# Expert rows returned to tokens by permutation turns into a turned sum, folded back once per layer

## The chip, the cores and the metric

The kernel runs on one core of a Trainium2 chip. Times are device microseconds of one execution. The core has TensorE (PE; its weight loads are listed as PEld), VectorE (DVE), ScalarE (ACT), GpSimd (POOL) and SyncE (SP), which starts the weight transfers. Everything is float32.

## The reference, cut to what matters

Four layers follow one another. Each has a token mixer of its own kind and then a mixture of experts; 128 context tokens and 128 latent tokens ("streams" 0 and 1) go through the same weights. The change lies in the expert part alone:

```python
def hier_moe(h, w_gr, b_gr, w_er, b_er, w_gate, w_up, w_down):     # 16 experts, two chosen per token
    t = h.reshape(-1, D_MODEL)                                     # 256 tokens x 1024
    ...
    combine = jnp.einsum('tk,tke->te', w, sel)                     # weight of each expert for each token
    hg = jnp.einsum('td,edf->tef', t, w_gate)
    hu = jnp.einsum('td,edf->tef', t, w_up)
    act = jax.nn.silu(hg) * hu * combine[:, :, None].astype(t.dtype)
    return jnp.einsum('tef,efd->td', act, w_down).reshape(h.shape)
```

The result is multiplied by a per-stream gate row (`gate[:, 1, s, :]`, 1024 wide) and added to the residual `hid`.

## The kernel before, in words

The 16 experts are worked through in eight pairs, x = 0 to 7 (`LAST` is 7). Each expert has 64 slots, so a pair fills the 128 partitions. For a pair, TensorE

- turns the tokens into slots (`gather`: 16 turns of 128x128, by the one-hot matrix `onehot` of tokens and slots; eight for each half t of the model dimension, four of them for each stream),
- turns the one-hot matrix with the routing weights in it (`turned_weights`), which ScalarE copies to `ghT`,
- makes the gate product and the up product (`pair_rows`, L1199), and, after VectorE's activation (L2175), the down product in two halves (`down_product`, L1243), with the activation turns of the next pair (L1222) between the halves,
- and brings the rows back to tokens (`scatter`, L1268): four products of 128x512 with `ghT`, two for each stream. A float32 product is two passes, listed as two matmuls; a turn (`nc.tensor.transpose`, a matmul in transpose mode) is one.

Before `scatter`, ScalarE copies the down product out of PSUM banks 6 and 7 (`y_evicted`, L1618). After it, VectorE multiplies each of the four results by the gate (L2184) and adds it to `hid` (L2188). In the last pair VectorE gates the rows first (L2247), and one add for each quarter follows (L2256).

TensorE's order in iteration x is written out by hand: gate product of x, up product of x, down product of x - 1, first half of the gather of x + 1, scatter of x - 1, second half of the gather of x + 1. In iteration 7 nothing is left to gather. There a branch stands between the scatter of pair 6 and the last down product: each engine reads a flag, whether any expert had more than 64 tokens in a layer (L1332 to L1339 on TensorE), and the other path signals a few semaphores and goes on. Then come the last down product and the last scatter.

Weights arrive in 2 MB loads, two for each of a pair's three matrices, in one fixed order on SP's queue into eight rooms. A load is started when the product that used its room before is done. The order is G, U of pair x, then D of pair x - 1, so the last loads of a layer are D of pairs 6 and 7. Next behind them are the loads of the next layer.

Of the kernel before, what the change touches and what calls it, by code (L numbers as in the profile page):

```python
# [19 lines left out]
ALU = mybir.AluOpType  # L20
# [3 lines left out]
P = 128  # L24
D = 1024
DC = D // P
S = 2
# [135 lines left out]
def build(nc, a, o):  # L163

    ctx = ExitStack()
    with ctx:
# [62 lines left out]
        ghT = carve(1536, 3, T)  # L229
        ysb = carve(2304, 1, D)  # L230
        ygated = [ysb, carve(4352, 1, D)]
# [4 lines left out]
        vactT = adarow[:, :].rearrange("p (c n) -> p c n", c=FF // P)  # L236
# [125 lines left out]
        out_scaled, out_added = sem("out_scaled"), sem("out_added")  # L362

# [36 lines left out]
        def row_bank(x, i):  # L400

            return {LAST - 1: (4, 5, 0, 1), LAST: (2, 3, 4, 5)}.get(x, (6, 7, 1, 2))[i]
# [228 lines left out]
        def _(pe):  # L631
# [200 lines left out]
            for n, l in enumerate(LAYERS):  # L832
# [331 lines left out]
                def gather(x, t):  # L1164

                    pe.wait_ge(onehot_ready, PAIRS * n + x + 1)
                    for s in range(S):
# [10 lines left out]
                    if t:  # L1178
                        turned_weights(x)
# [30 lines left out]
                def up_product(x):  # L1210
                    pe.wait_ge(act_ready, PAIRS * n + x)
                    if x >= 2:
                        pe.wait_ge(out_scaled, 4 * (PAIRS * n + x - 2) + 3)
                    pair_rows(x, "U", 1)

                def act_transposes(x):
                    pe.wait_ge(act_ready, PAIRS * n + x + 1)
                    pe.wait_ge(actT_ev, PAIRS * n + x)
                    if x >= 2:
                        pe.wait_ge(out_scaled, 4 * (PAIRS * n + x - 2) + 4)  # L1220
# [30 lines left out]
                def scatter(x):  # L1251

                    G = PAIRS * n + x
                    if x < LAST:
                        pe.wait_ge(y_ev, LAST * n + x + 1)
                    pe.wait_ge(gt_ev, G + 1)
                    pe.wait_ge(actT_ev, min(G + 2, PAIRS * (n + 1)))
                    if x >= LAST - 1:
                        pe.wait_ge(xg_ev, 2 * PAIRS * (n + 1))
                        pe.wait_ge(xg_merged, MERGES * (n + 1))  # L1260
                    if x:
                        pe.wait_ge(out_scaled, 4 * G)
                    for i in range(4):
                        s, j = divmod(i, 2)
                        if x == LAST:
                            pe.wait_ge(out_scaled, 4 * G + i + 1)
                        rows = ygated[s if x == LAST else 0]
                        nc.tensor.matmul(ps[row_bank(x, i)][:, :], ghT[:, x % 3, s * P:(s + 1) * P], rows[:, 0, j * SLOT_COLS:(j + 1) * SLOT_COLS],  # L1268
                                         start=True, stop=True).then_inc(out_mm, 1)

                def spilled():

                    pe.wait_ge(actT_ev, PAIRS * n + LAST + 1)
                    pe.wait_ge(y_ev, LAST * n + LAST)
                    pe.wait_ge(out_scaled, 4 * (PAIRS * n + LAST))
# [37 lines left out]
                for x in range(PAIRS):  # L1313
                    gate_product(x)
                    up_product(x)
                    if x:
# [5 lines left out]
                        scatter(x - 1)  # L1322
# [5 lines left out]
                    if x < LAST:  # L1328
                        gather(x + 1, 1)
# [11 lines left out]
                scatter(LAST)  # L1341
# [3 lines left out]
        def _(act):  # L1345
# [74 lines left out]
            for n, l in enumerate(LAYERS):  # L1420
# [175 lines left out]
                def weights_copied(x):  # L1596

                    act.wait_ge(gt_mm, PAIRS * n + x + 1)
                    A(ghT[:, x % 3, :], ps[3][:, 0:T], ACT.Copy).then_inc(gt_ev, 1)
# [37 lines left out]
                for x in range(PAIRS):  # L1637
# [7 lines left out]
                    if x:  # L1645
                        y_evicted(x - 1)
                        if x < LAST:
                            gathered(x + 1, 0)
# [15 lines left out]
        def _(dve):  # L1664
# [274 lines left out]
            def build_onehot(n, x):  # L1939
# [6 lines left out]
                link(V.tensor_tensor(onehot[:, :, :], slots, of_pair(slot_of), ALU.is_equal))  # L1946
# [388 lines left out]
```

## Time and profile before

| | |
|---|---|
| median of 3 runs | 1766.18 us (1766.02 to 1768.72) |
| the profiled execution | 1765.88 us, of which the traced span is 1764.1 us |
| TensorE, weight loads, VectorE, ScalarE busy | 1668.9, 834.1, 604.7, 370.3 us |
| moved | 614.06 MB, mean 348 GB/s |

The span is a sequence of four mixers and four expert stages. An engine's busy time is an average over all of them; the slices of the span, the chain of waits (followed back from the end of the program) and the idle times of single instructions tell what holds in a stage. Matmuls are pipelined: the duration of one is longer than the distance to the next, so costs are taken from distances.

### The profile page before, as it was taken

The page shows a single profiled execution, that of the slowest core. Times are in us where ns is not written, and L with a number is a line of the kernel's source. Part 1 is how long each engine was busy: PE and PEld are TensorE (multiplying, and loading weights), DVE is VectorE, ACT ScalarE, POOL GpSimd, SP SyncE. Part 2 cuts the span into 40 slices and gives each one's busy share as a digit, 9 for nine tenths or more (in the row PEclk, how much of TensorE's full clock was granted, in tenths as well). Part 3 has the DMA queues.
Part 4 walks back from the last instruction along what each step waited for, and adds up shares of the span by engine and source line. Part 5 has one row for each costly group of instructions (what it writes and reads, how often), then busy time and mean ns, then how long its engine had stood idle before and what let it go on. Part 6 is the DMA issues. An engine that isn't in the chain of part 4 may idle for free.

```text
span 1764.1 us, 20205 instructions
## 1 busy us (share of the span) xinstructions
PE 1668.9 (95%) x8226; PEld 834.1 (47%) x8226; DVE 604.7 (34%) x1327; ACT 370.3 (21%) x737; POOL 98.9 (6%) x156
## 2 busy tenths in 40 slices
PE   5999999999999999999999999989999999999997
PEld 2443333367544333334774433334787654433332
DVE  1142323300533323130076332314333894422333
ACT  2031111110432101021202211103222662311111
POOL 0000000000000000000000000000000971000000
PEclk9999999999999999999999999999999999999999
DMA  9999999987859999998746999999774584799995
GB/s 391 376 424 426 426 427 423 409 321 284 317 213 427 424 425 426 424 380 307 286 158 251 428 424 425 427 424 334 309 262 143 157 281 171 293 409 426 426 424 213
DMA packets 98705, 614.06 MB, mean 348 GB/s; under 512 B 8144, under 2 KB 8416, under 8 KB 52400
## 3 DMA queue, kind: packets, MB, share of 16 engines
q1 hardware_dynamic: 91952, 586.78, 81.6%
q0 software_dynamic: 6656, 25.91, 4.7%
q8 instruction: 70, 1.15, 0.3%
q14 instruction: 27, 0.22, 0.0%
HBM read 608.34 MB, written 4.33 MB: 347 GB/s over the span
## 4 chain that ended last, share of the span: by engine, by line
PE 72%; DMA 15%; DVE 7%; ACT 4%; issue 2%; SPq 0%; POOL 0%; DVEq 0%; ACTq 0%; POOLq 0%
PE psum L1199 20%; PE psum L639 13%; PE psum L1243 11%; PE psum L646 10%; DMA acc<-in_moe_w_down 7%; PE psum L1268 5%; PE psum L740 4%; DMA ring<-in_moe_w_down 3%; PE psum L677 2%; DMA ring<-in_moe_w_up 2%; DMA ring<-in_ada_w 1%; ACT arena L1618 1%; PE psum L1176 1%; DVE arena L2114 1%; ACT arena L1566 1%
## 5 line engine op out<-in xcount | busy, mean ns | idle before, releaser
L1199 PE MATMUL psum<-ring,arena 128*64 128x512 f32 x1152 | 254.2, 597 | 3.9 <-DMA ring<-in_moe_w_up 3.9
L639 PE MATMUL psum<-at,ring 128*128 128x256 f32 x1024 | 225.4, 382 | 4.3 <-ACT at L1404 3.4
L639 PEld LDWEIGHTS psum<-at,ring 128*128 128x128 f32 x1024 | 194.9, 191 | 32.5 <-ACT at L1404 3.5
L646 PE MATMUL psum<-ring,at 128*128 128x512 f32 (+1 forms) x416 | 172.4, 569 | 0.4 <-DVE at L2023 0.4
L1199 PEld LDWEIGHTS psum<-ring,arena 128*64 128x64 f32 x1152 | 81.8, 138 | 161.3 <-issue 161.3
L2175 DVE TENSOR_TENSOR arena<-arena,psum 128x512 f32<-128x512 f32 x32 | 33.6, 1051 | 360.3 <-PE psum L1199 360.3
L1199 PE MATMUL psum<-arena 128*64 128x512 f32 x512 | 142.6, 594 | 0.0
L1243 PE MATMUL psum<-arena 128*64 128x512 f32 x448 | 117.1, 600 | 13.2 <-DMA acc<-in_moe_w_down 7.7
L1268 PE MATMUL psum<-arena 128*128 128x512 f32 x256 | 118.3, 605 | 10.5 <-ACT arena L1618 4.5
L646 PEld LDWEIGHTS psum<-ring,at 128*128 128x128 f32 x416 | 75.2, 190 | 85.9 <-issue 83.5
L1957 DVE COPY_PREDICATED arena<-of_late,psum 128x512 f32<-128x512 int32 x56 | 40.8, 728 | 208.5 <-ACT arena L1611 206.9
L740 PE MATMUL psum<-ring,condT 128*32 128x512 f32 x768 | 92.4, 616 | 7.3 <-DMA ring<-in_ada_w 6.7
L1243 PE MATMUL psum<-ring,arena 128*64 128x512 f32 x384 | 87.2, 596 | 4.8 <-DMA ring<-in_moe_w_down 4.8
L2184 DVE TENSOR_TENSOR outtmp<-psum,gate 128x512 f32<-128x512 f32 x112 | 76.1, 680 | 45.3 <-PE psum L1268 45.3
L1199 PEld LDWEIGHTS psum<-arena 128*64 128x64 f32 x512 | 44.1, 137 | 86.5 <-issue 86.5
L1644 ACT ACTIVATE arena<-psum 128x512 f32<-128x512 f32 x32 | 19.1, 597 | 311.6 <-PE psum L1222 311.6
L2188 DVE TENSOR_TENSOR hid<-hid,outtmp 128x512 f32<-128x512 f32 x112 | 77.5, 692 | 3.9
L1268 PEld LDWEIGHTS psum<-arena 128*128 128x128 f32 x256 | 46.0, 189 | 69.1 <-issue 51.9
L1243 PEld LDWEIGHTS psum<-arena 128*64 128x64 f32 x448 | 35.7, 137 | 85.7 <-issue 85.7
L1176 PEld LDWEIGHTS psum<-arena,xn 128*128 128x128 f32 x448 | 50.1, 142 | 34.9 <-issue 33.8
L2087 DVE SCALAR_TENSOR_TENSOR arena<-psum,vecs,arena 128x254 f32<-128x254 f32 (+1 forms) x96 | 44.5, 479 | 52.4 <-ACT arena L1509 50.1
L1640 ACT ACTIVATE arena<-psum 128x512 f32<-128x512 f32 x32 | 19.1, 597 | 205.3 <-PE psum L1199 205.3
(327 smaller groups left out, 1890.5 us busy)
## 6 DMA issues: line engine op xcount, KB each, us to landing
ring<-in_ada_w SPq DMA_DIRECT2D x48, 2048.0 KB, 13.8
ring<-in_moe_w_gate SPq DMA_DIRECT2D x40, 2048.0 KB, 21.4
ring<-in_moe_w_up SPq DMA_DIRECT2D x32, 2048.0 KB, 19.6
ring<-in_moe_w_down SPq DMA_DIRECT2D x24, 2048.0 KB, 21.9
arena<-in_moe_w_down SPq DMA_DIRECT2D x24, 2048.0 KB, 26.3
arena<-in_moe_w_up SPq DMA_DIRECT2D x16, 2048.0 KB, 17.2
ring<-in_ssd_w_in SPq DMA_DIRECT2D x12, 2048.0 KB, 10.6
arena<-in_moe_w_gate SPq DMA_DIRECT2D x8, 2048.0 KB, 22.7
```

The costliest lines, as they stand in the source:

```text
L639: last = nc.tensor.matmul(dst, slot(k)[:, c, m * P:(m + 1) * P], src[:, c, :], start=(c == 0), stop=(c == nk - 1))
L646: last = nc.tensor.matmul(dst, src[:, c0 + c, s * P:(s + 1) * P], slot(k)[:, wc0 + c, 0:cols], start=(start and c == 0), stop=(stop and c ...
L677: last = nc.tensor.matmul(ps[b][:, :], rows[:, c, :], cols(c), start=(c == 0), stop=(c == DC - 1))
L740: last = nc.tensor.matmul(ps[7][32 * g:32 * g + 32, :], condp[:, 2 * q + c, :], slot_rows(k)[:, c, g * SLOT_COLS:(g + 1) * SLOT_COLS], sta ...
L1176: last = nc.tensor.transpose(bank(4 + s, 4, P)[:, cc, :], xn[:, s, c * P:(c + 1) * P], onehot[:, s, :])
L1199: last = nc.tensor.matmul(ps[b][e * CAP:(e + 1) * CAP, :], rows, block_rows[:, c, :], start=(h == 0 and c == 0), stop=(h == 1 and c == 3))
L1243: last = nc.tensor.matmul(ps[6 + j][e * CAP:(e + 1) * CAP, :], actT[:, x % 2, 2 * h + c, e * CAP:(e + 1) * CAP], rows[:, c, j * SLOT_COLS: ...
L1268: nc.tensor.matmul(ps[row_bank(x, i)][:, :], ghT[:, x % 3, s * P:(s + 1) * P], rows[:, 0, j * SLOT_COLS:(j + 1) * SLOT_COLS], start=True, ...
L1957: V.copy_predicated(xg[:, 4 * t:4 * t + 4, :], of_late[:, :, :].rearrange("p e j -> p (e j)").unsqueeze(1).to_broadcast([P, 4, P]), bank(5 ...
L2087: last = V.scalar_tensor_tensor(x[:, :, o0:o0 + w], src[:, :, i0:i0 + w], cw[:, tap * 32 + c:tap * 32 + c + 1], x[:, :, o0:o0 + w], ALU.mu ...
L2184: V.tensor_tensor(outtmp[:, j, :], ps[row_bank(x, i)][:, :], gate[:, 1, s, cols], ALU.mult).then_inc(out_scaled, 1)
L2188: V.tensor_tensor(hid[:, s, cols], hid[:, s, cols], outtmp[:, j, :], ALU.add).then_inc(out_added, 1)
```

## The change

Pairs 0 to 6 no longer give `hid` their rows directly. VectorE now takes the down product from PSUM and multiplies it by the gate row, once for each stream, into `y_rows` (`y_gated`; for pairs 1 to 6 the same instruction multiplies by the slot's routing weight). TensorE turns these rows, 128x128 at a time, with the turned one-hot matrix as the permutation: 16 turns a pair for pairs 1 to 6, and for pair 0, whose matrix still carries the weights, 16 products. The result is the transposed contribution; VectorE copies (pair 0) or adds (pairs 1 to 6) it to four `sums` in SBUF. The slot weights come from two small products per pair in `turned_weights`. In the last pair, between the two halves of the down product, 16 turns bring the sums back (`folded`) and VectorE adds them to `hid`. The last pair itself is scattered as before. `scatter` is split by stream and woven into the second half of the gather; the waits and PSUM banks follow. VectorE builds `onehot_w` in pair 7 (and pair 0) only.

```diff
+        y_rows = [ysb[:, 0, :], outtmp[:, :, :].rearrange("p j n -> p (j n)")]
...
+        sums = [mats[:, MAT_AT["dft_c"]:MAT_AT["seq_ns"] + 1, :].rearrange("p m n -> p (m n)"), gaterow[:, :], adarow[:, :],
+                dtw_flat[:, 512:1024]]
...
                     for s in range(S):
-                        last = nc.tensor.transpose(bank(3, S, P)[:, s, :], onehot_w[:, s, :], mat("ident"))
+                        turned = onehot if 0 < x < LAST else onehot_w
+                        last = nc.tensor.transpose(ps[3][:, s * P:(s + 1) * P], turned[:, s, :], mat("ident"))
+                    if 0 < x < LAST:
+                        for s in range(S):
+                            last = nc.tensor.matmul(ps[3][:, T + 2 * s:T + 2 * s + 2], onehot[:, s, :], perm[:, 6, s, x:x + 2],
+                                                    start=True, stop=True)
                     last.then_inc(gt_mm, 1)
...
                 def down_product(x, between=None):
                     pe.wait_ge(actT_ev, PAIRS * n + x + 1)
-                    pe.wait_ge(y_ev, LAST * n + x)
-                    if 2 <= x < LAST:
-                        pe.wait_ge(out_scaled, 4 * (PAIRS * n + x - 2) + 2)
+                    pe.wait_ge(y_ev, S * (LAST * n + x))
+                    if 1 <= x < LAST:
+                        pe.wait_ge(out_added, 4 * (LAST * n + x))
...
                     for h in range(2):
                         if h and x == LAST:
+                            folded()
                             arrive(k + 1)
...
-                def scatter(x):
+                def scatter(x, s):
 
                     G = PAIRS * n + x
-                    if x < LAST:
-                        pe.wait_ge(y_ev, LAST * n + x + 1)
+                    pe.wait_ge(y_ev, S * (LAST * n + x) + s + 1)
                     pe.wait_ge(gt_ev, G + 1)
...
+                    for h in range(2):
+                        dst = bank(row_bank(x, 2 * s + h), 4, P)
+                        for c in range(4):
+                            rows = y_rows[s][:, (4 * h + c) * P:(4 * h + c + 1) * P]
+                            to = ghT[:, x % 2, s * P:(s + 1) * P]
+                            if x:
+                                last = nc.tensor.transpose(dst[:, c, :], rows, to)
+                            else:
+                                last = nc.tensor.matmul(dst[:, c, :], rows, to, start=True, stop=True)
+                        last.then_inc(out_mm, 1)
+
+                def folded():
+
+                    pe.wait_ge(out_added, 4 * LAST * (n + 1))
+                    for i in range(4):
+                        for c in range(4):
+                            last = nc.tensor.transpose(bank(fold_bank(i), 4, P)[:, c, :], sums[i][:, c * P:(c + 1) * P], mat("ident"))
+                        last.then_inc(fold_mm, 1)
...
                         if x < LAST:
                             gather(x + 1, 0)
-                        scatter(x - 1)
+                        scatter(x - 1, 0)
+                        if x < LAST:
+                            gather(x + 1, 1, [0])
+                        scatter(x - 1, 1)
+                        if x < LAST:
+                            gather(x + 1, 1, [1])
...
                 down_product(LAST)
-                scatter(LAST)
+                scatter_last()
...
-                def y_evicted(x):
-
-                    act.wait_ge(slot_done, AT[n, f"D{x}.1"] + 1)
-                    A(ysb[:, 0, :].rearrange("p (j n) -> p j n", j=2), psum[:, 6:8, :], ACT.Copy).then_inc(y_ev, 1)
...
+                def y_gated(x):
+
+                    dve.wait_ge(slot_done, AT[n, f"D{x}.1"] + 1)
+                    dve.wait_ge(gt_ev, PAIRS * n + x + 1)
+                    rows = psum[:, 6:8, :].rearrange("p j n -> p (j n)")
+                    for s in range(S):
+                        if x:
+                            w = T + 2 * s
+                            last = V.scalar_tensor_tensor(y_rows[s], rows, ghT[:, x % 2, w:w + 1], gate[:, 1, s, :], ALU.mult, ALU.mult)
+                        else:
+                            last = V.tensor_tensor(y_rows[s], rows, gate[:, 1, s, :], ALU.mult)
+                        last.then_inc(y_ev, 1)
+
                 def add_rows(x, i):
...
                     if x:
                         dve.wait_ge(out_added, 4 * (LAST * n + x - 1) + i + 1)
-                    V.tensor_tensor(hid[:, s, cols], hid[:, s, cols], outtmp[:, j, :], ALU.add).then_inc(out_added, 1)
+                        last = V.tensor_tensor(sums[i], sums[i], rows, ALU.add)
+                    else:
+                        last = V.tensor_copy(sums[i], rows)
+                    last.then_inc(out_added, 1)
...
                     activated(x)
...
+                    if x:
+                        y_gated(x - 1)
                     if x < LAST:
                         merged(n, x + 1, 0)
...
+                    dve.wait_ge(fold_mm, 4 * n + i + 1)
+                    cols = slice(j * 512, (j + 1) * 512)
+                    V.tensor_tensor(hid[:, s, cols], hid[:, s, cols], ps[fold_bank(i)][:, :], ALU.add).then_inc(fold_added, 1)
```

## Rows read from the trace of the kernel before

**Rows 1.** The page, part 1: busy time and share of the span.
```profile
PE 1668.9 (95%) x8226; PEld 834.1 (47%) x8226; DVE 604.7 (34%) x1327; ACT 370.3 (21%) x737; POOL 98.9 (6%) x156
```

**Rows 2.** The page, part 2: GB/s in 40 slices of 44 us.
```profile
GB/s 391 376 424 426 426 427 423 409 321 284 317 213 427 424 425 426 424 380 307 286 158 251 428 424 425 427 424 334 309 262 143 157 281 171 293 409 426 426 424 213
```

**Rows 3.** Busy time by stretch, layer 0's expert stage; last: clock, DMA share, GB/s.
```profile
120.00:318.00 198.00, 194.26 (x906) 74.77 (x902) 56.27 (x99) 27.02 (x45) 0.00 (x0) 1.00 1.01 425
```

**Rows 4.** The chain of waits: start, us, what; down products of layers 0 and 1.
```profile
150.43 3.43 PE psum L1243 x16
...
177.84 3.43 PE psum L1243 x16
...
686.79 3.65 PE psum L1243 x16
...
745.82 3.65 PE psum L1243 x16
```

**Rows 5.** Timeline: half down products after a wait; in brackets the idle time before.
```profile
289.18 3.65 PE L1243 MATMUL psum<-arena 128*64 128x512 f32 x16 [1.71 <-DMA arena<-in_moe_w_down]
...
745.82 0.61 PE L1243 MATMUL psum<-arena 128*64 128x512 f32 x1 [1.89 <-DMA acc<-in_moe_w_down]
...
1156.78 3.65 PE L1243 MATMUL psum<-arena 128*64 128x512 f32 x16 [1.90 <-DMA arena<-in_moe_w_down]
...
1186.85 0.91 PE L1243 MATMUL psum<-arena 128*64 128x512 f32 x1 [2.45 <-DMA acc<-in_moe_w_down]
...
1730.42 0.61 PE L1243 MATMUL psum<-arena 128*64 128x512 f32 x1 [1.47 <-DMA acc<-in_moe_w_down]
```

**Rows 6.** Timeline after the down product of pair 0, layer 0.
```profile
157.97 1.09 PE L1176 MATMUL psum<-arena,xn 128*128 128x128 f32 x8
...
159.72 0.73 DVE L1957 COPY_PREDICATED arena<-of_late,psum 128x512 f32<-128x512 int32 x1 [8.00 <-ACT arena L1611]
...
160.35 0.67 DVE L2184 TENSOR_TENSOR outtmp<-psum,gate 128x512 f32<-128x512 f32 x1
...
162.70 1.04 PE L1176 MATMUL psum<-arena,xn 128*128 128x128 f32 x8
...
163.89 7.09 PE L1199 MATMUL psum<-ring,arena 128*64 128x512 f32 x32
```

**Rows 7.** Groups of instructions: count, then busy us, mean ns.
```profile
L1946 DVE TENSOR_TENSOR arena<-mats,dtw 128x256 f32<-128x256 f32 x28 | 11.7, 417 | 0.1
...
L763 PE MATMUL psum<-mats,adarow 128*128 128x8 f32 x32 | 4.1, 255 | 0.7 <-ACT adarow L1359 0.7
```

**Rows 8.** Timeline, end of layer 0: after pair 6's down product.
```profile
326.57 1.02 ACT L1618 ACTIVATE arena<-psum 128x1024 f32<-128x1024 f32 x1 [3.00 <-PE psum L1243]
327.65 3.70 PE L1268 MATMUL psum<-arena 128*128 128x512 f32 x8 [1.12 <-ACT arena L1618]
...
331.28 7.09 PE L1243 MATMUL psum<-arena 128*64 128x512 f32 x32
...
338.42 2.48 DVE L2247 TENSOR_TENSOR arena<-psum,gate 128x512 f32<-128x512 f32 x4 [4.21 <-PE psum L1243]
```

**Rows 9.** Timeline, layer 1: products of 128 columns.
```profile
535.60 3.81 PE L1158 MATMUL psum<-arena,xn 128*128 128x128 f32 x32 [0.44 <-issue]
```

**Rows 10.** TensorE's sequencer (PEldq) at the branch, layer 0: ns, then start.
```profile
L1332 PEldq TENSOR_LOAD <-ovi x1: 491/491/491, 327.7 to 327.7; - x1
...
L1339 PEldq EVENT_SEMAPHORE  x1: 51/51/51, 329.5 to 329.5; - x1
```

**Rows 11.** Layer 2, pair 6: from the chain, and a stretch with its granted clock.
```profile
1186.85 5.35 PE psum L1243 x16
...
1188.00:1196.00 8.00, 8.00 (x34) 2.72 (x30) 0.00 (x0) 0.60 (x1) 0.00 (x0) 0.85 1.01 420
```

**Rows 12.** Timeline, layer 1: turns before the experts, then large products.
```profile
524.66 1.07 PE L778 MATMUL psum<-mats,xn 128*128 128x128 f32 x8
...
529.64 3.64 PE L740 MATMUL psum<-ring,condT 128*32 128x512 f32 x32
```

More of the change, by code:

```diff
@@ L1162, in gather_first, with gather @@
                     turned_weights(0)
-                def gather(x, t):
+                def gather(x, t, streams=range(S)):
                     pe.wait_ge(onehot_ready, PAIRS * n + x + 1)
-                    for s in range(S):
+                    for s in streams:
                         if s:
@@ L1177, in gather @@
                         last.then_inc(xg_mm, 1)
-                    if t:
+                    if t and S - 1 in streams:
                         turned_weights(x)
@@ L1267, in scatter @@
-                        rows = ygated[s if x == LAST else 0]
-                        nc.tensor.matmul(ps[row_bank(x, i)][:, :], ghT[:, x % 3, s * P:(s + 1) * P], rows[:, 0, j * SLOT_COLS:(j + 1) * SLOT_COLS],
-                                         start=True, stop=True).then_inc(out_mm, 1)
+                        pe.wait_ge(out_scaled, 4 * n + i + 1)
+                        if s:
+                            pe.wait_ge(fold_added, 4 * (n + 1))
+                        nc.tensor.matmul(ps[row_bank(LAST, i)][:, :], ghT[:, LAST % 2, s * P:(s + 1) * P],
+                                         y_rows[s][:, j * SLOT_COLS:(j + 1) * SLOT_COLS], start=True, stop=True).then_inc(last_mm, 1)
@@ L1327, in _ @@
                         act_transposes(0)
-                    if x < LAST:
-                        gather(x + 1, 1)
+                        gather(1, 1)
                     if x == LAST:
@@ L1945, in build_onehot @@
                 slots = mat("iota").unsqueeze(1).to_broadcast(shape)
-                link(V.tensor_tensor(onehot[:, :, :], slots, of_pair(slot_of), ALU.is_equal))
-                V.tensor_tensor(onehot_w[:, :, :], onehot[:, :, :], of_pair(slot_w), ALU.mult).then_inc(onehot_ready, 1)
+                last = V.tensor_tensor(onehot[:, :, :], slots, of_pair(slot_of), ALU.is_equal)
+                if x == LAST:
+                    link(last)
+                    last = V.tensor_tensor(onehot_w[:, :, :], onehot[:, :, :], of_pair(slot_w), ALU.mult)
+                last.then_inc(onehot_ready, 1)
             def merged(n, x, t):
@@ L2239, in _ @@
                             dve.sem_inc(v_scaled, 4 * E)
-                G = PAIRS * n + LAST
-                dve.wait_ge(slot_done, AT[n, f"D{LAST}.1"] + 1)
-                dve.wait_ge(out_mm, 4 * G)
                 for i in range(4):
                     s, j = divmod(i, 2)
-                    V.tensor_tensor(ygated[s][:, 0, j * 512:(j + 1) * 512], ps[6 + j][:, :], gate[:, 1, s, j * 512:(j + 1) * 512],
-                                    ALU.mult).then_inc(out_scaled, 1)
+                    dve.wait_ge(fold_mm, 4 * n + i + 1)
+                    cols = slice(j * 512, (j + 1) * 512)
+                    V.tensor_tensor(hid[:, s, cols], hid[:, s, cols], ps[fold_bank(i)][:, :], ALU.add).then_inc(fold_added, 1)
+                dve.wait_ge(slot_done, AT[n, f"D{LAST}.1"] + 1)
+                for i in range(4):
+                    s, j = divmod(i, 2)
+                    cols = slice(j * 512, (j + 1) * 512)
+                    V.tensor_tensor(y_rows[s][:, cols], ps[6 + j][:, :], gate[:, 1, s, cols], ALU.mult).then_inc(out_scaled, 1)
                 def add_last(i):
```

49 lines of the change are left out of this document (23 added, 26 removed).

## The prediction

> **What bounds the kernel now.** The page comes first, and it misleads: TensorE is busy for 95% of the span [rows 1], so taking TensorE time away looks like gain. The slices of the span say otherwise. In each of the four expert stages the transfers move 424 to 428 GB/s, slice after slice [rows 2], and over 198 us of the first one the 16 DMA engines are busy throughout (share 1.01, 425 GB/s) while the granted clock is 1.00 [rows 3]. So two things run at their limit side by side, and the question is which one sets the end of a stage.
>
> The chain of waits answers it. Early in a stage a pair takes TensorE 177.84 - 150.43 = 27.41 us from down product to down product. Late in a stage the down products of pairs 4 and 6 start 745.82 - 686.79 = 59.03 us apart, 29.5 us a pair [rows 4]. TensorE needs 27.4 and gets the weights every 29.5: it lives on the rooms filled ahead, and when they are used up it waits at the down product. The idle times there are 1.71 to 2.45 us [rows 5], about the difference of 2.1. The last of these waits, in pair 6, is there in all four layers. Its load is the end of an unbroken stream, so **its landing does not depend on how fast TensorE was before**. What TensorE saves ahead of it becomes a longer wait; only what comes after it moves the end of the layer. The four layers then follow one another through TensorE, and what one loses at its end all later work inherits.
>
> **The change, up to the last wait.** Let E be the end of a down product. Before, the next gate product starts at E + 5.92 (157.97 to 163.89): 8 gather turns, four scatter products in 8 passes (3.70 [rows 8]), 8 more turns and two weight turns; these last 10 turns take 163.89 - 162.70 = 1.19, so 0.12 each [rows 6]. A two-operand VectorE instruction costs 0.67 for 128x512 there and 0.42 for 128x256 [rows 7], which puts a gating of 128x1024 at about 1.2 (bounds: ScalarE's copy of that size, 1.02 [rows 8], and twice 0.67). After the change VectorE gates stream 0 by E + 1.3, with 0.1 to reach TensorE, and stream 1 by E + 2.5. TensorE does 8 gather turns (0.95), waits to 1.3, 8 scatter turns (2.25), 4 gather turns (2.75), 8 scatter turns (3.7). The last 4 gather turns wait for VectorE's merge, which now stands behind both gatings: 2.5, a compare and a copy of 0.73 [rows 6], about 3.6, so no wait; 4.2. Two weight turns and four tiny passes at 0.13 (4.1 / 32 [rows 7]) end at 5.0: **0.9 less per pair** (1.3 less if nothing waits; no gain if merge and gating are half as slow again). Pair 0 is scattered by real products of 128 columns, 32 passes at 3.81 / 32 = 0.12 [rows 9] where the others need 16 turns: 6.9, 1.0 more than before. Pair 1's weight turn adds 0.5 ahead of its gate product. Up to pair 6's down product TensorE gains 5 x 0.9 - 1.0 - 0.5 = 3.0 us a layer.
>
> I cost this at nothing, because the stream of loads covers it; without that cover it is 3.0 us a layer of gain. Also at nothing: ScalarE's copy that goes away (ScalarE waits for TensorE anyway), VectorE's lighter one-hot step, and VectorE's gatings and adds, 2 x 1.2 + 4 x 0.7 = 5.2 against 8 x 0.69 before; VectorE is needed next by the activation, which comes only after the next gate and up products. The new waits of the down product and the up product on earlier adds are met a whole pair ahead. Nothing moves on SP's or POOL's queue.
>
> **After the last wait.** Before, from the end of pair 6's down product to the start of pair 7's takes 331.28 - 326.57 = 4.71: ScalarE's copy 1.02, then four scatter products [rows 8]. After: stream 0 gated at 1.3, 8 turns to 2.25, stream 1 gated at 2.5, 8 turns to 3.45. That alone would save 1.2. But between this scatter and the last down product stands the branch on overflow (L1332 to L1339). TensorE's sequencer read the flag at 327.7, the moment the scatter's wait was met, and was through at 329.55: 1.85 us [rows 10], hidden so far by 3.6 us of products. Now only 0.95 us of turns follow the last wait. The branch runs from 2.5 to 4.35, and with the next waits the down product starts at about 4.55: 0.15 saved. Between the two halves of that product come 16 turns of the sums, 16 x 0.12 = 1.9. VectorE's four adds of the folded sums (2.8) fit into 1.9 + 3.5 us up to the product's end; VectorE sat idle there for 4.21 [rows 8]. Were they not to fit, the last gating would start late by the excess. Sum: **+1.8 us a layer**. Bounds: +0.7 if the branch stays hidden; +2.5 if a gating takes 1.4 and a turn 0.14. Four layers: +7.2 (2.8 to 10).
>
> **The clock.** After an idle of 1.90 us the next half product took its usual 3.65; after 2.45 us, in layer 2, it took 5.35, with a granted clock of 0.85, a mean over stretches at 1.2 and at 2.4 GHz [rows 5, 11]. That is 1.70 us lost. With TensorE's pair at 26.5, the idle time of a pair grows to 29.5 - 26.5 = 3.0, beyond 2.45. A slow product uses up 1.7 of it, so the next idle is 1.3 and harmless: drops should alternate. What counts is whether pair 6 is hit, as there nothing absorbs it.
> Layer 0 waits first at pair 5, idle 1.71, and TensorE is now up to 2.1 us earlier there (0.5 + 1.0 - 4 x 0.9): hit. Pair 6 is then spared.
> Layer 1 has its pair 4 at 686.79, and 29.5 before that pair 3 is nearly in time: pair 4 is hit, 5 spared, 6 hit.
> Layer 3 waits only at pair 6, idle 1.47; its pair 5 now waits some 1.5, harmless; pair 6 is hit.
> Layer 2 has its drop at pair 6 today, and I leave it.
> Two new drops: +3.4. With other parities it is from one fewer (-1.7) to three more (+5.1).
>
> **Sum.** 7.2 + 3.4 = **+10.6 us**. The profiled execution took 1765.88, of which the span is 1764.1; the median shown is 1766.18, 0.3 above it. So the span goes to 1774.7, the median to **1776.8**.
>
> **Rivals.**
> *Faster, because TensorE does bind.* For it speaks its 95%; against it the wait in pair 6 of every layer. If loads landed early enough for pair 6, each layer would change by -3.0 + 1.8 = -1.2: 1761.4, and 1753 with 1.3 saved per pair. It decides when pair 6 starts its down product earlier within its layer than now. Chance 0.06.
> *No difference.* The branch stays hidden, +0.7 a layer, and no new drop: +2.8, 1769.0; with layer 2's drop gone as well, 1767.3. For it: TensorE's queue hides it today. Against it: the sequencer read the flag only when the wait was met. Chance 0.14.
> *More clock drops.* Around pair 6's scatter, TensorE now has turns and waits for 4.6 us where there were products; if that lowers the clock, the last down product starts at half rate, 1.7 more in each layer: 1783.6. Against it: from 524.66 to 529.64 TensorE did turns, small products and waits, and the large products after it ran 3.64 for 32, full rate [rows 12]. The Trainium skill, "TensorE: Matmul & The Clock Gate", Part 4, says that a transpose-mode matmul does not count as TensorE activity as a product does and does not bring the full clock. By that rule this rival, and slow gate products beside it, would be the rule and not the exception; the stretch just named does not agree. Chance 0.19.
> *The forecast*, one to three drops at most and the branch in the open: 0.61.
>
> **Numbers.** About 0.2% (3.5 us) is what a measurement of this kernel can tell from no change. The forecast and the clock rival end slower: 0.80; same 0.14; faster 0.06. Eight times in 10 I expect 1768 to 1784.5: the lower end takes in tails of 0.7 with one drop fewer or none more, the upper end tails of 2.5 with three drops or the clock rival. The forecast alone: 1772 to 1781.
>
> **What would show it.** Right: idle before the down products of pairs 4 to 6 near 3 us or, after a slow one, 1.3; transfers still near 426 GB/s through the stages; scatter turns near 0.12 each; the branch of TensorE's sequencer starting with the second scatter and an idle of about 1 us before the last down product; 16 turns inside it; each expert stage some 2 us longer at its end. Wrong: pair 6's down product starting earlier in its layer (the loads did not bind), the last down product following the turns at once (branch hidden), or gate products at half rate.

## The result, and the profile after

The changed kernel takes 1797.53 us (median of 4 runs, 1794.21 to 1803.49) against 1766.91 (1766.02 to 1768.72) for the kernel before on the same chip: a ratio of 1.0172, interval 1.0153 to 1.0191, or 30.6 us more. The forecast was 10.6 more, 18 at the upper end of its range. The profiled execution is the slowest of the four: 1803.49, with a span of 1801.6.

Part 1 of the page of the changed kernel answers [rows 1]: TensorE's busy time is almost the same, so what was added is not work.

```profile
PE 1667.5 (93%) x8674; PEld 875.3 (49%) x8674; DVE 597.3 (33%) x1263; ACT 344.3 (19%) x709; POOL 98.9 (5%) x156
```

The waits of TensorE (us in total, times, longest) say what came in its place. The down product's waits for weights are there as before, and a new one stands on top, on nothing that the profile shows.

```profile
PE psum L1256 <- issue: 16.7, 4, 6.2
PE psum L1256 <- DMA ring<-in_moe_w_down: 11.7, 7, 2.6
PE psum L1256 <- DMA acc<-in_moe_w_down: 9.9, 4, 2.7
PE psum L1256 <- DMA arena<-in_moe_w_down: 9.4, 4, 2.6
```

Four times, up to 6.24: once a layer. The timeline of layer 0's end, which answers [rows 8], shows the tail as the forecast had it. Pair 6's down product ends and VectorE gates at 328.86 (E); the turns follow; the last down product starts at E + 4.53 (forecast 4.55), behind an idle of 0.91; 16 fold turns take 338.87 - 336.98 = 1.89 inside it.

```profile
328.86 1.28 DVE L2221 SCALAR_TENSOR_TENSOR arena<-psum,arena,gate 128x1024 f32<-128x1024 f32 x1 [8.37 <-PE psum L1256]
...
330.20 1.09 PE L1281 MATMUL psum<-arena 128*128 128x128 f32 x8 [1.39 <-DVE arena L2221]
...
331.39 1.09 PE L1281 MATMUL psum<-arena,outtmp 128*128 128x128 f32 x8
...
333.39 3.65 PE L1256 MATMUL psum<-arena 128*64 128x512 f32 x16 [0.91 <-issue]
336.98 0.66 PE L1291 MATMUL psum<-mats 128*128 128x128 f32 x4
...
338.87 3.65 PE L1256 MATMUL psum<-arena 128*64 128x512 f32 x16
```

The other three layers differ. In the chain of waits, the rows of the same place in layers 1, 2 and 3 (start, us, what):

```profile
765.03 1.09 PE psum L1281 x8
766.12 6.24 issue
772.36 5.81 PE psum L1256 x16
778.17 1.90 PE psum L1291 x16
...
1219.12 5.96 issue
1225.07 6.43 PE psum L1256 x16
...
1773.20 3.64 issue
1776.83 5.33 PE psum L1256 x16
```

After the last turn TensorE does nothing for 6.24, 5.96 and 3.64 us, and the half product behind the hole takes 5.81, 6.43 and 5.33 us instead of 3.65. The chain names no releaser; the rows of TensorE's sequencer do (line 1371 is the test of the overflow flag; lines 1374 to 1377 are the four increments in the arm that is entered). First layers 1, 2 and 3 of the branch (ns, then start), then the increments of layer 3:

```profile
L1371 PEldq COMPARE_BRANCH  x1: 5737/5737/5737, 765.9 to 765.9; - x1
...
L1371 PEldq COMPARE_BRANCH  x1: 5468/5468/5468, 1218.8 to 1218.8; - x1
...
L1371 PEldq COMPARE_BRANCH  x1: 335/335/335, 1772.8 to 1772.8; - x1
...
L1375 PEldq EVENT_SEMAPHORE  x1: 51/51/51, 1773.3 to 1773.3; - x1
...
L1376 PEldq EVENT_SEMAPHORE  x1: 51/51/51, 1776.4 to 1776.4; - x1
```

The same branch in the kernel before, all four layers (shortest, median, longest):

```profile
L1333 PEldq COMPARE_BRANCH  x4: 365/416/427, 328.5 to 1740.0; - x4
```

So two branches took 5.7 and 5.5 us instead of 0.4, and in layer 3 a hole of 3.1 us opened between two increments just behind the branch. The branch jumps over TensorE's overflow code, which never runs here. The transfers by queue, from 769 to 770 us, inside the branch of layer 1 (765.9 to 771.6), show a packet of the instruction queue:

```profile
q1 hardware_dynamic: 51, 0.39, 92.0%
q8 instruction: 1, 0.02, 6.9%
```

The page counts 74 such packets with 1.21 MB, 16 KB each: TensorE's own program, fetched piece by piece through the DMA engines that carry the weights (without TensorE's overflow code, in experiment 1, there are 70, one fewer for each layer). The previous packet came at 736. In layers 2 and 3 there is one at 1221.8 and at 1774.0, inside those holes.

The kernel before has a packet behind the branch too (layer 1: at 759.2, 3.8 us behind the start of a branch of 0.4), but there nothing waits for it. Here TensorE goes on 2.4 to 2.5 us behind the start of the packet in all three layers: from 769.14 to 771.60, from 1221.77 to 1224.31 and, at the hole of layer 3, from 1774.02 to 1776.42.

Busy time, clock (third from the end) and DMA share in the hole of layer 1, and in the product behind it: the granted clock has left 1.00, and a mean of 0.60 over the second stretch says that much of it ran at 1.2 GHz instead of 2.4.

```profile
766.00:772.00 6.00, 0.12 (x2) 0.00 (x0) 1.36 (x3) 0.00 (x0) 0.00 (x0) 0.83 1.01 419
772.00:778.00 6.00, 5.64 (x16) 1.75 (x16) 0.00 (x0) 0.00 (x0) 0.00 (x0) 0.60 1.01 400
```

**The account.** From the start of pair 6's down product to the first gating of the last pair, layers 0 to 3 took 19.7, 19.7, 21.4 and 19.7 us before and 21.6, 30.6, 31.1 and 27.4 now: 30.2 of the 37.5 us between the two spans. Against layer 0's 0.91 the holes are 5.33 + 5.05 + 2.73 = 13.1 longer, and the slow half products lose 2.16 + 2.78 + 1.68 = 6.6 against 3.65. These 19.7 us were in no term of the forecast, and 10.6 + 19.7 is 30.3. The other 7.3 us lie ahead of pair 6's down product, which comes 2.3, 3.1, 0.9 and 1.1 us later in layers 0 to 3, counted from the start of the program or from that gating in the layer before.

### The profile page after: what moved, and what is told of

Same layout as the page of the kernel before. It is cut to its first block, busy times and chain, and to the rows that moved or that the text cites. A ratio compares the mean times of both kernels' runs of the same rounds, so it can differ in the third digit from the quotient of the medians.

```text
span 1801.6 us, 21113 instructions
## 1 busy us (share of the span) xinstructions
PE 1667.5 (93%) x8674; PEld 875.3 (49%) x8674; DVE 597.3 (33%) x1263; ACT 344.3 (19%) x709; POOL 98.9 (5%) x156
## 3 DMA queue, kind: packets, MB, share of 16 engines
q8 instruction: 74, 1.21, 0.3%
## 4 chain that ended last, share of the span: by engine, by line
PE 68%; DMA 18%; DVE 7%; issue 3%; ACT 2%; SPq 1%; POOL 0%; DVEq 0%; ACTq 0%; POOLq 0%
PE psum L1211 17%; PE psum L646 13%; PE psum L653 11%; PE psum L1256 10%; DMA acc<-in_moe_w_down 7%; DMA ring<-in_moe_w_down 6%; PE psum L747 4%; PE psum L684 2%; DMA ring<-in_moe_w_up 2%; DMA acc<-in_moe_w_up 2%; PE psum L1281 1%; DMA ring<-in_ada_w 1%; PE psum L1188 1%; PE psum L1283 1%; DVE arena L2149 1%
## 5 line engine op out<-in xcount | busy, mean ns | idle before, releaser
L1211 PE MATMUL psum<-ring,arena 128*64 128x512 f32 x1152 | 255.0, 597 | 6.9 <-DMA ring<-in_moe_w_up 6.9
L1256 PE MATMUL psum<-arena 128*64 128x512 f32 x448 | 129.4, 649 | 36.0 <-issue 16.7
L1211 PEld LDWEIGHTS psum<-ring,arena 128*64 128x64 f32 x1152 | 83.0, 138 | 162.1 <-issue 161.9
L1211 PE MATMUL psum<-arena 128*64 128x512 f32 x512 | 142.8, 594 | 1.3 <-DMA acc<-in_moe_w_up 0.7
L1256 PE MATMUL psum<-ring,arena 128*64 128x512 f32 x384 | 90.7, 615 | 11.7 <-DMA ring<-in_moe_w_down 11.7
L2221 DVE SCALAR_TENSOR_TENSOR arena<-psum,arena,gate 128x1024 f32<-128x1024 f32 x24 | 30.8, 1283 | 200.1 <-PE psum L1256 200.1
L1256 PEld LDWEIGHTS psum<-arena 128*64 128x64 f32 x448 | 39.0, 148 | 112.6 <-issue 112.6
L1211 PEld LDWEIGHTS psum<-arena 128*64 128x64 f32 x512 | 45.0, 137 | 85.8 <-issue 85.6
L1678 ACT ACTIVATE arena<-psum 128x512 f32<-128x512 f32 x32 | 19.1, 597 | 339.4 <-PE psum L1234 339.4
L1650 ACT ACTIVATE arena<-psum 128x512 f32<-128x512 f32 x56 | 33.5, 597 | 166.5 <-PE psum L1188 166.5
L1188 PE MATMUL psum<-arena,xn 128*128 128x128 f32 x448 | 64.6, 278 | 0.3
L1426 ACT ACTIVATE arena<-hid 128x512 f32<-128x512 f32 x36 | 22.6, 628 | 195.4 <-DVE hid L2308 103.2
L1256 PEld LDWEIGHTS psum<-ring,arena 128*64 128x64 f32 x384 | 28.1, 141 | 64.9 <-issue 64.9
L1674 ACT ACTIVATE arena<-psum 128x512 f32<-128x512 f32 x32 | 19.1, 597 | 205.2 <-PE psum L1211 205.2
## 6 DMA issues: line engine op xcount, KB each, us to landing
ring<-in_moe_w_gate SPq DMA_DIRECT2D x40, 2048.0 KB, 21.4
arena<-in_moe_w_down SPq DMA_DIRECT2D x24, 2048.0 KB, 27.4
```

What stands on the lines that cost most here:

```text
L1188: last = nc.tensor.transpose(bank(4 + s, 4, P)[:, cc, :], xn[:, s, c * P:(c + 1) * P], onehot[:, s, :])
L1211: last = nc.tensor.matmul(ps[b][e * CAP:(e + 1) * CAP, :], rows, block_rows[:, c, :], start=(h == 0 and c == 0), stop=(h == 1 and c == 3))
L1256: last = nc.tensor.matmul(ps[6 + j][e * CAP:(e + 1) * CAP, :], actT[:, x % 2, 2 * h + c, e * CAP:(e + 1) * CAP], rows[:, c, j * SLOT_COLS: ...
L1426: A(squares[which if n else 1][:, 0, cols], hid[:, s, cols], ACT.Square, accum_out=stat[:, 20 + 2 * s + half:21 + 2 * s + half]).then_inc( ...
L1650: A(xg[:, 4 * t:4 * t + 4, :], bank(4, 4, P), ACT.Copy).then_inc(xg_ev, 1)
L2221: last = V.scalar_tensor_tensor(y_rows[s], rows, ghT[:, x % 2, w:w + 1], gate[:, 1, s, :], ALU.mult, ALU.mult)
```

## The experiments

Theory F: the branch is late because the code that it jumps to has not been fetched, and this hangs on where the branch stands in the program. Rivals: B, the test of the flag is slow by itself where little work lies ahead of it; C, the turns lower the clock and the branch only shows it.

**1. Nothing to jump over.** TensorE's overflow code is left out.

```diff
                         with pe.If(flag > 0):
-                            spilled()
+                            pe.sem_inc(v_xt, 4)
```

> The changed kernel with TensorE's overflow code left out: the arm that is never entered here holds one semaphore increment instead of some 260 instructions, so the taken branch jumps over almost nothing. The flag is still read and compared. Theory F (the 5.5 and 5.7 us at the branch of layers 1 and 2, and the 3 us hole behind it in layer 3, are TensorE waiting for instructions that have to be fetched, because the jump lands in a piece of the program that is not there yet; the 5.3 to 6.4 us instead of 3.65 us of the product behind it follow from the clock falling in the hole): every branch takes 0.3 to 0.4 us, the last down product begins 4.5 us after the pair 6 down product ends in all four layers, and the time is 1777 to 1782 us (1766.9 plus the 10.6 us of the forecast, and up to 4 us for what was not accounted for). Rival B (reading and testing the flag is slow by itself where little work lies in front of it): unchanged, 1795 to 1800 us. Rival C (the turns in front of the branch lower the clock, and the branch only shows it): unchanged, 1795 to 1800 us.

1779.84 us (1777.79 to 1781.36), ratio 1.0074 (1.0057 to 1.0091); ratios and differences here are to the kernel before, run on the same chip with each. The branch rows, and the chain at the end of layer 1:

```profile
L1371 PEldq COMPARE_BRANCH  x4: 223/289/354, 331.9 to 1754.7; - x4
```

```profile
750.67 5.35 PE psum L1256 x16
...
762.77 1.09 PE psum L1281 x8
763.87 0.77 issue
764.63 3.65 PE psum L1256 x16
768.29 1.90 PE psum L1291 x16
```

The flag is still read, the turns still run. The hole is 0.77, the product behind it is at full rate, and 17.3 of the 30.6 us are gone. B and C, which saw no change here, fall. The row of 750.67 is pair 6's down product, slow behind its wait for weights, as the forecast had it.

**2. The changed kernel, its code moved.** Nothing but 128 increments of an unused semaphore ahead of TensorE's first wait.

```diff
+            for _ in range(128):
+                pe.sem_inc(pad, 1)
             pe.wait_ge(vecs_in, 16)
             pe.wait_ge(mats_in, 16)
```

> The changed kernel with nothing changed but 128 increments of an unused semaphore in front of TensorE's first wait, where the engine waits over 10 us for its first data: all later code of TensorE stands 128 instructions further on, and the branches of layers 1, 2 and 3 move from some 210 to 240 instructions behind the last fetch before them to some 85 to 110. Theory F: the jump then lands in the piece that was fetched ahead; all four branches take 0.3 to 0.4 us and the time is 1777 to 1782 us. Rivals B and C: nothing near the branch changed, so 1795 to 1800 us.

1778.67 us (1777.29 to 1780.12), ratio 1.0072 (1.0055 to 1.0089).

```profile
L1374 PEldq COMPARE_BRANCH  x4: 318/330/463, 329.5 to 1751.8; - x4
```

No instruction near the branch differs, and 18.5 us are gone. What changed for the branches is their place in the program.

**3. The kernel before, its code moved** the other way into trouble: 176 increments at the same spot.

> The kernel before with nothing changed but 176 increments of an unused semaphore in front of TensorE's first wait: the branches of layers 1, 2 and 3 move from some 45 to 60 instructions behind the last fetch before them to some 220 to 235, which is where they stand in the changed kernel. Theory F: two or three of the branches become late by 5 us, of which 1.7 us stay hidden under the scatter products; with the clock falling in the hole each costs 3.5 to 5.5 us, and the time is 1774 to 1784 us. Rivals B and C: 1766 to 1769 us, as before.

1789.97 us (1787.16 to 1792.0), ratio 1.0136 (1.0118 to 1.0154). The branch rows, and the chain at the end of layer 1 (line 1271 is the scatter by products):

```profile
L1336 PEldq COMPARE_BRANCH  x4: 341/3138/6038, 335.6 to 1761.3; - x4
```

```profile
764.59 3.70 PE psum L1271 x8
768.29 3.78 issue
772.07 8.80 PE psum L1246 x32
```

The unchanged computation now has the same late branches: 6038 and 5912 ns in layers 1 and 2. Even 3.70 us of scatter products don't cover them: 3.78 stay open, and the product behind takes 8.80 instead of 7.09 [rows 8]. Both late branches end 2.5 us behind the start of the next packet. Layer 3 has the hole of the changed kernel's layer 3, 3.1 us between two increments, of which the scatter leaves 1.0 open:

```profile
L1340 PEldq EVENT_SEMAPHORE  x1: 51/51/51, 1761.9 to 1761.9; - x1
...
L1341 PEldq EVENT_SEMAPHORE  x1: 51/51/51, 1765.0 to 1765.0; - x1
```

The time is 6 us above what F expected, because the increments were costed at nothing. TensorE started at 27.8 us instead of 10.7, and layer 0 ended 7.1 us later (345.5 against 338.4).

**4. The control,** 64 increments.

> The kernel before with 64 such increments, as a control of what the increments themselves cost: the branches move to some 110 to 125 instructions behind the last fetch, far from where they are late. Theory F and rivals B and C alike: 1766 to 1769 us, branches of 0.35 to 0.45 us.

1773.41 us (1771.72 to 1775.5), ratio 1.0044 (1.0028 to 1.0061): 6.9 us slower, which neither theory expected.

```profile
L1336 PEldq COMPARE_BRANCH  x4: 318/338/457, 330.4 to 1745.8; - x4
```

The branches are as fast as expected. The profile puts 1.7 us of the loss into products at the start and 2.7 into the attention stage of layer 1, where 0.8 of it is a wait for a load (`in_ada_w`) that the kernel before does not have. The rest falls into stretches at a lower granted clock. Clock (third from the end) in about the same work, first before (0.85 and 0.87), then the control (0.53 and 0.68):

```profile
25.00:30.00 5.00, 3.60 (x36) 0.74 (x32) 0.42 (x2) 0.00 (x0) 0.00 (x0) 0.85 1.01 394
467.00:480.00 13.00, 11.40 (x97) 7.76 (x96) 10.29 (x31) 7.46 (x31) 2.89 (x3) 0.87 1.03 414
```

```profile
26.00:32.00 6.00, 4.67 (x36) 1.23 (x36) 0.00 (x0) 0.00 (x0) 0.00 (x0) 0.53 1.02 388
468.90:484.90 16.00, 15.31 (x108) 10.20 (x105) 11.69 (x34) 8.68 (x35) 2.90 (x3) 0.68 1.02 410
```

Why a shift of the code changes the clock there stays open. It bounds what the shifted kernels can show: some 7 us. The late branches are read from their own rows, not from the total alone.

**5. The branch earlier.** The same kernel as the change, nothing left out; the test stands right behind pair 6's down product, and both arms hold the turns.

```diff
-                        scatter(x - 1, 0)
                         if x < LAST:
+                            scatter(x - 1, 0)
                             gather(x + 1, 1, [0])
-                        scatter(x - 1, 1)
-                        if x < LAST:
+                            scatter(x - 1, 1)
                             gather(x + 1, 1, [1])
...
                         with pe.If(flag > 0):
+                            scatter(LAST - 1, 0)
+                            scatter(LAST - 1, 1)
                             spilled()
                         with pe.Else():
+                            scatter(LAST - 1, 0)
+                            scatter(LAST - 1, 1)
                             pe.sem_inc(v_xt, 4)
```

> The changed kernel with the branch put ahead of pair 6's turns, right behind its down product (both arms then hold the turns), and nothing left out. Theory F: the jump still lands where nothing is fetched in layers 1 and 2 (by its place some 235 to 250 instructions behind the last fetch), so the branch itself stays at 5 to 6 us there, but 3.65 us of the down product and 1.3 us of gating now lie beside it; the last down product no longer waits for the branch, and the time is 1774 to 1784 us. Rival: TensorE's queue is empty by the time the branch is reached, so that nothing covers it: 1790 to 1800 us.

1775.19 us (1773.1 to 1778.03, 8 runs), ratio 1.0048 (1.0029 to 1.0067), the best complete form of the change.

```profile
L1370 PEldq COMPARE_BRANCH  x4: 365/422/1283, 324.0 to 1744.3; - x4
```

The time was as expected, the branches were not: only layer 2's was late, by 0.9. The place expected for them was wrong. In layers 1 to 3 they stand right behind a fetch. In layer 2 that is only 1.2 us behind the start of its packet, and this branch, too, ends 2.5 us behind it, like the late ones: the piece was still on its way. So this run does not tell what a covered branch of 5.5 us costs. It does hide the branch: in layer 0, where no clock drop interferes, the tail is 20.6 us where experiments 1 and 2 have 21.5 and 21.7.

The branches of six programs side by side. Counted are TensorE's records in the trace between the start of the last 16 KB fetch and the branch, layers 0 to 3, with the time of the branch in ns:

```
before              206: 365   51: 427   61: 416   44: 417
before, moved 64     26: 457  136: 345  120: 318  124: 330
before, moved 176   120: 365  210:6038  210:5912  217: 341, then a hole of 3.1 us
changed             150: 365  236:5737  215:5468  213: 335, then a hole of 3.1 us
changed, moved 128   60: 463  159: 330  135: 318  143: 330
branch earlier       94: 365   27: 421   19:1283   31: 422
```

Up to 206 records behind a fetch the jump costs 0.3 to 0.5 us, but for the one at 19. From 210 on it costs 5.5 to 6.0, or (layer 3 of two programs) it still arrives in fetched code whose end then comes within a few instructions. The code jumped over is some 260 instructions, about as many as there are between two fetches. The reading that fits: the jump leads one piece ahead, which is there, or from the end of a piece two ahead, which is not.

The Trainium skill, "Runtime: NRT & Kernel Launch", section "Instruction fetch mechanics", states this as a rule: instructions come in blocks of 16 KiB (256 of them), fetched strictly in sequence, and a taken branch to a target outside the current window of two pages has to wait for a DMA fetch. The packets of 16 KB and the jump in the table agree.

**6. The price of the fold.** Experiment 1 with the 16 fold turns left out; VectorE adds what lies in the banks.

> The first experiment's kernel (the change with TensorE's overflow code left out) with the fold's 16 turns left out as well: VectorE adds what lies in the banks, so the output is another one. It prices the forecast's term of 1.9 us a layer for the fold. If the fold lies on the path that sets the end, as forecast, the tail from the pair 6 down product to the first gating of the last pair goes from 21.5 to 23.1 us down to 19.6 to 21.2 us, and the time is 7.6 us below the first experiment's 1779.8 us: 1770 to 1774 us. Rival: VectorE's additions of pair 6 and of the fold set that end, and the turns lie beside them: 1778 to 1781 us.

1771.26 us (1765.37 to 1773.33, 10 runs), ratio 1.0014 (0.9997 to 1.0031), against 1.0074 for experiment 1: some 10 us. In the chain the two halves of the last down product, between which experiment 1 has the 1.90 us of the fold, are one piece.

```profile
762.34 7.10 PE psum L1256 x32
```

The tails are 19.4, 20.8, 19.2 and 19.2, shorter than experiment 1's 21.5, 23.1, 22.9 and 22.8 by 2.1, 2.3, 3.7 and 3.6. The last two steps hold a clock drop of pair 6's product as well (1.6 and 1.5). The fold lies on the path, at 2.0 to 2.2 us a layer where the forecast had 1.9.

**7 and 8. Where TensorE's gain went.** Half of each down weight of pairs 1 to 6 is not transferred; all products still run. Once for the kernel before, once for the change moved by 128. The two rooms that are loaded in halves get the same cut.

```diff
-                        load(k, rooms[ROOM[k]].rearrange("p (c n) -> p c n", c=2 * c), rows[:, x + PAIRS * e, :, :])
+                        m = c if w[0] == "D" and x else 2 * c
+                        load(k, rooms[ROOM[k]].rearrange("p (c n) -> p c n", c=2 * c)[:, 0:m, :], rows[:, x + PAIRS * e, 0:m, :])
```

> The kernel before with only half of each down weight of pairs 1 to 6 transferred (the other half of the room keeps what lay there, so the output is another one); every product still runs. A pair then has 10.5 MB instead of 12.6 MB to load, some 24.7 us at 425 GB/s, less than TensorE's 27.4 us. Theory F says that the products of before wait for weights only in the last two or three pairs of layers 0 to 2: those waits go, each stage takes TensorE's 197 us as in layer 3, and the time falls by 10 to 30 us, to 1736 to 1757 us. Rival D (the stage's time does not come from loads at all): 1764 to 1769 us. The run is above all the partner of the next one.

> The changed kernel, shifted by 128 instructions so that no branch is late, with the same half transfers of down weights. Theory F says that the change does make TensorE's share of a pair 1.1 us shorter and that waits for weights ate this gain: with fewer bytes to wait for, the six pair cycles from pair 1 on give 6.5 us a layer, the longer first pairs take back 1.0 and the tail 1.8, so this kernel is 8 to 18 us faster than its partner with the same half transfers, the other sign than with full transfers (12 us slower). Rival D (the gain is not there, or goes elsewhere): as with full transfers, 8 to 14 us slower than its partner.

Before: 1743.41 (1739.95 to 1745.64). Changed: 1730.99 (1728.83 to 1733.76), 12.4 us faster, where with full transfers it is 12.1 slower. No down product waits for weights in either. The chain, down products of pairs 1 and 2 in layer 3, first the kernel before, then the change: 27.41 and 26.32 us a pair.

```profile
1598.88 3.43 PE psum L1245 x16
...
1626.29 3.43 PE psum L1245 x16
```

```profile
1590.23 3.43 PE psum L1261 x16
...
1616.55 3.43 PE psum L1261 x16
```

From the first gate product to pair 6's down product a layer takes 4.7 us less (190.4 against 195.1 in layers 0 and 3); the tail takes 1.6 back. With full transfers the same gain of 1.1 a pair is there early in the stage and then ends as a wait. The changed kernel's timeline, layer 3, pairs 4, 5 and 6 (pairs 0 to 3 wait for nothing):

```profile
1701.26 3.65 PE L1256 MATMUL psum<-ring,arena 128*64 128x512 f32 x16 [0.56 <-DMA ring<-in_moe_w_down]
...
1730.73 3.65 PE L1256 MATMUL psum<-arena 128*64 128x512 f32 x16 [2.58 <-DMA arena<-in_moe_w_down]
...
1760.28 1.09 PE L1256 MATMUL psum<-arena 128*64 128x512 f32 x1 [2.74 <-DMA acc<-in_moe_w_down]
```

In the kernel before, that layer waits only at pair 6, 1.47 us [rows 5].

**9 and 10. A shorter tail.** The kernel before without TensorE's overflow code, and the same with the first half of the last down product ahead of pair 6's scatter, in banks 2 and 3 (the last scatter goes to banks 0, 1, 4 and 5).

```diff
                         if h and x == LAST:
+                            scatter(LAST - 1)
                             arrive(k + 1)
...
-                                    last = nc.tensor.matmul(ps[6 + j][e * CAP:(e + 1) * CAP, :], actT[:, x % 2, 2 * h + c, e * CAP:(e + 1) * CAP],
+                                    last = nc.tensor.matmul(ps[(2 if x == LAST else 6) + j][e * CAP:(e + 1) * CAP, :], actT[:, x % 2, 2 * h + c, e * CAP:(e + 1) * CAP],
```

> The kernel before with TensorE's overflow code left out, as in the first experiment. Its branches were never late, so by theory F there is nothing to gain: 1764 to 1769 us; its code moves by some 260 instructions a layer, which in the control moved 7 us by other ways, so up to 1774 us is possible. If the branches of the kernel before were late too and only hidden, this run shows branches of under 0.3 us and a time below 1764 us. It is the partner of the next run.

> A candidate that uses what the tail showed: the kernel before with TensorE's overflow code left out, and the first half of the last pair's down product put straight behind pair 6's (into two other banks), ahead of pair 6's scatter products, so that ScalarE's 1.1 us eviction of pair 6's rows and the branch lie under it. By theory F the tail is what counts, because nothing waits for weights there: 1.1 us less in each layer, 4.5 us in all against its partner without the move, that is 1759 to 1765 us. Rival: the weights of the last pair have not landed by then, and TensorE waits for them instead: no change, or up to 4 us slower.

Without the overflow code: 1767.35 (11 runs), ratio 1.0006 (0.9996 to 1.0016), no gain, as expected. With the half product ahead: 1765.36 (11 runs), ratio 0.9986 (0.9977 to 0.9995), 2.0 us below its partner where 4.5 were expected. The tail gives 19.0, 18.7, 20.1 and 18.5 against 19.7 in every layer of the partner (in layer 2 pair 6's product lost 1.4 to the clock here). TensorE's idle behind pair 6 is gone, but in layers 0 to 2 the chain now runs over VectorE: its eight operations on pair 6's rows and its own test of the flag reach up to the last gating, which starts 0.5, 0.3 and 0.2 us behind the last down product. This kernel beats both by a little, by less than a shift of code moved in experiment 4, so the tails say more than the total; a form that keeps TensorE's overflow code was not tried.

## Why the prediction was wrong

The direction and the mechanism of the tail held; the size did not, and 1797.5 lies outside 1768 to 1784.5.

- **The step that failed: "The branch runs from 2.5 to 4.35".** The 1.85 us came from one row of layer 0 [rows 10] and were taken for a property of the branch. They were a property of where it stood. The change added TensorE instructions ahead of it, the branches of layers 1 to 3 went from 44 to 61 records behind a fetch to 213 to 236, and they or the code behind them became late. Experiments 1 to 3 show it from both sides. In layer 0, where the place was harmless, the last down product started within 0.02 us of the forecast. The bound of "+2.5" a layer had no such case in it.
- **The clock behind the hole.** The rival of "more clock drops" named this product and its 1.7 us, and the product did lose 1.7 to 2.8 in three layers, but the cause was another: with the hole gone and the turns kept (experiments 1 and 2) it takes 3.65. The rule on transposes that the rival cites from the Trainium skill ("TensorE: Matmul & The Clock Gate", Part 4) would lead one to expect this product slow in those two kernels too; at 3.65 in all eight of its rows they do not agree with it.
- **"Its landing does not depend on how fast TensorE was before":** held, as far as it says that nothing comes earlier. TensorE gains 1.09 a pair (forecast 0.9), the gain becomes waits, and pair 6's down product starts no earlier in its layer: 2.7, 1.6, 0.9 and 1.1 us later behind the first gate product, in layers 0 to 3 (in layer 3 197.8 against 196.8). Experiments 7 and 8 show the absorbed gain by setting it free. With fewer bytes the rival "Faster, because TensorE does bind" comes true. Two readings on the way were off without moving the sum: rows 5 hold a wait of 1.47 beside those of 1.71 to 2.45, and rows 2 a slice of 423 GB/s in the first stage.
- **The tail of +1.8 a layer:** held where no branch is late. Experiment 2 has 21.7, 21.4, 22.9 and 21.3 against 19.7, 19.7, 21.4 and 19.7: +2.0, 1.7, 1.5 and 1.6.
- **"Two new drops: +3.4":** the size held, the reason did not. Pair 6 was hit in layers 1 and 3, as named, with 5.22 and 5.08 instead of 3.65. But the step that picks the products, by the length of the idle before them and in turns ("drops should alternate"), fails in the rows of the changed kernel: in layer 0 both pair 4 and pair 5 were hit, in layer 1 neither, after the same 2.4 to 2.6 us.

```profile
260.83 5.35 PE L1256 MATMUL psum<-ring,arena 128*64 128x512 f32 x16 [2.59 <-DMA ring<-in_moe_w_down]
...
291.47 5.35 PE L1256 MATMUL psum<-arena 128*64 128x512 f32 x16 [2.40 <-DMA arena<-in_moe_w_down]
...
722.92 3.65 PE L1256 MATMUL psum<-arena 128*64 128x512 f32 x16 [2.60 <-DMA arena<-in_moe_w_down]
```

In the control a half product was slow after 1.98; in experiment 2 pair 6's was at full rate after 2.73 and 2.71 (layers 0 and 3), and in layer 1 its idle is only 0.61. So it was in part luck that the hits on pair 6 came as named.
- **The rest.** Without late branches the change costs 12.1 to 13.3 us (experiments 2 and 1), against the 10.6 of the sum. That they lie near it is in part luck. In the profiled run of experiment 2 the tails add 6.7 us, pair 6 has no new drop, and 5.3 us come ahead of pair 6's product, which the forecast put at nothing because "the stream of loads covers it"; in experiment 1 the tails add 9.7, new drops included, and 5.1 come ahead. Kernels without the change have 1.7, 4.7 and 5.9 us of the same (experiments 9, 4 and 10), so it is not shown to be the change's, and its cause is open.

## What to carry to other kernels

Before work behind a wait is taken away, list what the engine's sequencer does between that wait and the next heavy instruction, and ask what each of these costs uncovered and in the worst place, not in the row at hand. A branch over long code that never runs is priced by its place in the program: keep it short, put it where a product lies beside it (experiment 5 hid branches of 0.4 to 1.3 us so; one of 5.5 was not tried), and look at its rows in every layer. Where transfers set the pace, an engine's savings end as waits, and only the part of the stage behind the last transfer is gained or lost; leaving out the same bytes in both kernels shows what the savings were worth.

## What the runs showed of the hardware

- A taken branch on TensorE cost 0.2 to 0.5 us where its target had been fetched, and 5.5 to 6.0 us where it had not, with the DMA engines at 425 GB/s of weights. Running over the end of the fetched code just behind a jump cost 3.1 us (layer 3 of two programs). In all these late cases, and in a branch of 1.3 us whose piece was still on its way, TensorE went on 2.3 to 2.5 us behind the start of the 16 KB packet it waited for; the packet itself took 1.0 to 1.1.
- Code that is only moved can change the time: by 23.4 us with 176 instructions (7.1 at the start, most of the rest late branches), and by 6.9 with 64, where no branch was late and the granted clock fell in other stretches.
- Increments of a semaphore on TensorE took 0.15 us each: 48 more of them (176 against 128) moved its first product from 20.5 to 27.8 us.
